# Half of the contraction of two F32 projections in fp32r with remainders, with norm sums as adds and a second output queue

**Profile.** How to read it: one execution, slowest core, us unless ns; L and a number is a source line. 1 busy time by engine, 2 the same in 40 slices (tenths; PEclk the granted TensorE clock), 3 DMA queues, 4 the chain that set the end, 5 groups by cost and what they waited for, 6 DMA issues and landing times.

```text
span 469.1 us, 7458 instructions; the slowest of 8 cores (459.0 to 469.1 us)
## 1 busy us (share of the span) xinstructions
PE 458.2 (98%) x3150; PEld 413.7 (88%) x3150; DVE 274.6 (59%) x400; ACT 240.6 (51%) x357; POOL 53.5 (11%) x51
## 2 busy tenths in 40 slices
PE   8899999999999999999999999999999999999995
PEld 4677888977777789988999999999999999999984
DVE  2750077936211397855232979988665843757672
ACT  4744612563341788864333676766565723541361
POOL 0024320000110222344000000000000000006100
PEclk9988899999999999999988899999999999888889
DMA  7969705820001744446769788989897788677861
GB/s 185 331 224 295 230 9 176 257 99 0 1 0 47 223 132 139 136 136 176 225 199 279 226 250 267 273 269 267 280 273 265 250 266 264 202 216 218 242 210 45
DMA packets 25824, 91.25 MB, mean 195 GB/s; under 512 B 3048, under 2 KB 3320, under 8 KB 25664
## 3 DMA queue, kind: packets, MB, share of 16 engines
q1 hardware_dynamic: 23760, 83.41, 57.6%
q0 software_dynamic: 1888, 7.35, 5.3%
q10 hardware_dynamic: 144, 0.04, 0.0%
HBM read 90.25 MB, written 0.52 MB: 194 GB/s over the span
## 4 chain that ended last, share of the span: by engine, by line
PE 83%; issue 6%; DVE 4%; ACT 3%; DMA 2%; SPq 1%; POOL 0%; POOLq 0%; DVEq 0%
PE PS L478 22%; PE PS L489 16%; PE PS L479 8%; PE PS L455 7%; PE PS L456 7%; PE PS L457 7%; PE PS L482 2%; DMA XRAW<-in_xt 2%; PE PS L737 2%; PE PS L725 1%; DVE WIN L1407 1%; PE PS L637 1%; ACT HIGH L792 1%; PE PS L659 1%; PE PS L481 1%
## 5 line engine op out<-in xcount | busy, mean ns | idle before, releaser
L1075 DVE TENSOR_TENSOR LOW<-RAW,HIGH 128x1024 fp32r<-128x1024 f32 (+2 forms) x110 | 128.7, 1193 | 33.7 <-ACT HIGH L792 33.4
L792 ACT ACTIVATE HIGH<-RAW 128x1024 fp32r<-128x1024 f32 (+2 forms) x110 | 110.9, 1023 | 61.0 <-DMA RAW<-in_w 60.7
L478 PE MATMUL PS<-ACT_A,HIGH 128*128 128x288 f32 x392 | 99.0, 342 | 0.4 <-DVE TMP L1119 0.2
L479 PE MATMUL PS<-ACT_A,LOW 128*128 128x144 f32 x392 | 90.1, 230 | 0.0
L478 PEld LDWEIGHTS PS<-ACT_A,HIGH 128*128 128x128 f32 x392 | 74.1, 189 | 2.0 <-issue 1.9
L479 PEld LDWEIGHTS PS<-ACT_A,LOW 128*128 128x128 f32 x392 | 75.3, 192 | 0.1
L478 PE MATMUL PS<-HID,HIGH 128*128 128x288 f32 x248 | 60.8, 339 | 0.8 <-DVE LOW L1075 0.8
L479 PE MATMUL PS<-HID,LOW 128*128 128x144 f32 x248 | 56.9, 229 | 0.0
L478 PEld LDWEIGHTS PS<-HID,HIGH 128*128 128x128 f32 x248 | 46.6, 188 | 1.1 <-DVE LOW L1075 1.1
L479 PEld LDWEIGHTS PS<-HID,LOW 128*128 128x128 f32 x248 | 47.3, 191 | 0.0
L1258 DVE TENSOR_REDUCE SM<-PS 128x1 f32<-128x384 f32 (+1 forms) x18 | 16.0, 888 | 37.0 <-PE PS L641 29.5
(11 more groups left out here) (258 smaller groups left out, 745.1 us busy)
## 6 DMA issues: line engine op xcount, KB each, us to landing
RAW<-in_w SPq DMA_DIRECT2D x147, 512.0 KB, 4.9
XTOK<-in_xtok POOLq DMA_DIRECT2D x8, 512.0 KB, 7.6
XRAW<-in_xt SPq DMA_DIRECT2D x7, 512.0 KB, 12.2
CONSTR_RAW<-in_constr POOLq DMA_DIRECT2D x1, 1164.0 KB, 10.9
RAW<-in_misc SPq DMA_DIRECT2D x3, 264.0 KB, 11.7
H<-in_xt POOLq DMA_DIRECT2D x1, 576.0 KB, 10.1
XRAW<-in_xt SPq DMA_DIRECT2D x2, 256.0 KB, 5.6
RAW<-in_w SPq DMA_DIRECT2D x2, 256.0 KB, 6.8
```

The costliest lines, as they stand in the source:

```text
L478: pe.matmul(both, high, mv, start=first, stop=False)
L479: ins = pe.matmul(low_o, low, mv[:, 0:T], start=False, stop=False)
L792: return act.activation(dst, src, ACT.Copy, **more)
L1075: return dve.tensor_tensor(dst, src, hi.bitcast(F32), ALU.subtract)
```

**Old kernel.**

- time, median of 3 runs: 470.05 us (469.67 to 470.17)
- the profiled execution: 471.73 us, span of its slowest core 469.1 us
- spans of cores 0-3, granted clock: 468.7 to 469.1 us, 0.942 to 0.943
- spans of cores 4-7, granted clock: 459.0 to 462.8 us, 0.960 to 0.966
- busy on the slowest core: TensorE 458.2 us (98%), VectorE 274.6 (59%), ScalarE 240.6 (51%), GpSimd 53.5 (11%)
- DMA: 91.25 MB, 195 GB/s over the span

**Reference program.**

```python
def first_block(x, p, g_mix, w_in, ...):            # B=1, S=1024, d=1024, one layer
    z = rms_norm(h, g_mix) @ w_in
    y_a, y_b = sliding_window_attention(...) @ w_br_swa, forgetting_attention(...) @ w_br_fox
    gates = sigmoid(gate_logits)
    mixed = gates[0] * y_a + gates[1] * y_b
    h = h + mixed @ w_mix_out                                   # mix, 1024x1024
    u = rms_norm(h, g_mlp)
    h = h + square(relu(u @ w_ff1)) @ w_ff2                     # up, down, 1024x4096
    ple_gate = sigmoid(rms_norm(h, g_ple) @ w_ple_gate)         # embedding gate (ple), 1024x1024
    h = h + ple_gate * (p @ w_ple_proj)
    return rms_norm(h, g_final)

def second_block(x, norm_w, pool_in_w, ...):
    u, gate = split(rms_norm_2(x, norm_w) @ pool_in_w, 2)       # pool0..pool3, 1024x2048
    pooled = trailing means of u (2, 4, 8, 16 frames) - u
    y = (pooled @ group_w + group_b) * scale * silu(gate)       # group0, group1
    return rms_norm_2(x + y @ pool_out_w, final_norm_w)         # out0, out1
```

**Patch.** The first two of the four chunks of mix0, mix1, ple0 and ple1 are split into `HIGH` and `LOW` and multiplied as in the gates; the last two stay plain F32 and add into the same banks. For them the input's blocks 0 to 3 are made in two parts (`MIXS`, `PLES`). A gate slab's partial sums are then added (`low_part` on ScalarE, `add_up` on VectorE), and a mix slab's are added with two adds instead of one. The sum of squares over four blocks is two adds instead of one reduction; the first half's stands three chunks later. `pool2` is copied from PSUM by ScalarE before VectorE scales it. The first half of the output leaves through ScalarE's queue. Several semaphores are merged, which changes no order.

```diff
+HALF_SPLIT = ('mix0', 'mix1', 'ple0', 'ple1')
+SPLIT = FIRST + [c for c, (stage, i) in enumerate(ORDER) if (stage.startswith(SPLIT_STAGES) or stage in HALF_SPLIT and i < 2) and c not in FIRST]
...
+        MIXS = PLES = ACT_A[:, 4:8, :, :]
...
@@ tensor, dense(c)
-                tile, ready = moves[name]
+                tile, ready = HALF_MOVES[name[:-1]] if name in HALF_SPLIT and i < 2 else moves[name]
...
@@ scalar
+                if half == 0 and f"{name}0" in HALF_SPLIT:
+                    for k in range(4):
+                        on.wait_ge(*ready(k))
+                        copy(HALF_MOVES[name][0][:, k, 0, :], H[:, k, :], scale=gain[:, k:k + 1]).then_inc(*half_high.up(name, k))
+                    return
...
+                if name == "fox0":
+                    on.wait_ge(*mixed.of(0))
+                    copy(MIXS[:, :, 0, :], MIX[:, 0:4, :]).then_inc(*half_high.up("mix", 0))
-                if name.startswith(("up", "down")):
+                if name.startswith(("up", "down")) or name in HALF_SPLIT and not name.startswith("mix"):
                     low_part(name)
+                if name == "down0":
+                    split_to(c + AHEAD + 1)
...
+                    if name == "pool2":
+                        on.wait_ge(*last(name))
+                        copy(v[:, :, 0:OWN], PS[:, banks_of(name):banks_of(name) + 4, 0:OWN]).then_inc(*pg_copied.up())
...
+            on.wait_ge(*res_set[0].of())
+            act.dma_start(out[:, 0:512], RES[:, 0:512]).then_inc(*res_out[0].up())
+            on.wait_ge(*res_out[0].of())
@@ vector, reduce(name, half)
-                dve.tensor_reduce(SQR[:, half, which, :], SQ[:, 2 * half + which, :, :].rearrange("p k t -> p t k"), AX.X, ALU.add).then_inc(
-                    *norm_reduced.up(name, half))
+                n = 2 if name == "final" else 1
+                sq = SQ[:, 2 * half:2 * half + n, :, :]
+                dve.tensor_tensor(sq[:, :, 0:2, :], sq[:, :, 0:2, :], sq[:, :, 2:4, :], ALU.add).then_inc(*norm_paired.up(name, half))
+                on.wait_ge(*norm_paired.of(name, half))
+                dve.tensor_tensor(SQR[:, half, 0:n, :], sq[:, :, 0, :], sq[:, :, 1, :], ALU.add).then_inc(*norm_reduced.up(name, half))
...
@@ vector, chunk loop
+                if name == "fox0":
+                    on.wait_ge(*half_high.of("mix", 0))
+                    less(MIXS[:, :, 1, :], MIX[:, 0:4, :], MIXS[:, :, 0, :]).then_inc(*half_low.up("mix", 0))
...
+                    for k in range(4):
+                        on.wait_ge(*half_high.of(to, k))
+                        tile = HALF_MOVES[to][0]
+                        dve.scalar_tensor_tensor(out=tile[:, k, 1, :], in0=H[:, k, :], scalar=gain[:, k:k + 1],
+                                                 in1=tile[:, k, 0, :].bitcast(F32), op0=ALU.mult, op1=ALU.subtract).then_inc(*half_low.up(to, k))
...
@@ vector, end of a mix slab
-                    dve.tensor_tensor(h, h, sums, ALU.add).then_inc(*h_added.up("mix", s))
+                    dve.tensor_tensor(v, h, PS[:, b0:b0 + 4, T:2 * T], ALU.add).then_inc(*mix_part.up(s))
+                    on.wait_ge(*mix_part.of(s))
+                    dve.tensor_tensor(h, v, sums, ALU.add).then_inc(*h_added.up("mix", s))
@@ vector, end of a ple slab
+                    add_up(name)
...
-                        dve.tensor_tensor(v[:, b, :], sums[:, b, :], per_token(ROOT[:, :], 2), ALU.mult).then_inc(*ple_scaled.up(q))
+                        dve.tensor_tensor(v[:, b, :], v[:, b, :], per_token(ROOT[:, :], 2), ALU.mult).then_inc(*ple_scaled.up(q))
@@ sync
-            for half in range(2):
-                on.wait_ge(*res_set[half].of())
-                sp.dma_start(out[:, 512 * half:512 * half + 512], RES[:, 512 * half:512 * half + 512]).then_inc(*res_out.up(half))
-            on.wait_ge(*res_out.all())
+            on.wait_ge(*res_set[1].of())
+            sp.dma_start(out[:, 512:], RES[:, 512:]).then_inc(*res_out[1].up())
+            for half in range(2):
+                on.wait_ge(*res_out[half].of())
```

More of the change, by code:

```diff
@@ L61 @@
 FIRST = [c for pair in zip(MISC, CHUNKS["kb"]) for c in pair]
-SPLIT = FIRST + [c for c, (stage, _) in enumerate(ORDER) if stage.startswith(SPLIT_STAGES) and c not in FIRST]
+HALF_SPLIT = ('mix0', 'mix1', 'ple0', 'ple1')
+SPLIT = FIRST + [c for c, (stage, i) in enumerate(ORDER) if (stage.startswith(SPLIT_STAGES) or stage in HALF_SPLIT and i < 2) and c not in FIRST]
 MISC_W = 264
@@ L285, in build @@
         o_copied = signal("o_copied", o_parts)
-        split_slabs = [(s,) for s in SLABS if s.startswith(SPLIT_STAGES) and not s.startswith("out")]
+        split_slabs = [(s,) for s in SLABS if s.startswith(SPLIT_STAGES) and not s.startswith("out") or s in HALF_SPLIT and not s.startswith("mix")]
         slab_part, slab_sum = signal("slab_part", split_slabs), signal("slab_sum", split_slabs)
@@ L295, in build @@
         mix_gated = signal("mix_gated", [("swa",), (0,), (1,)])
-        mixed = signal("mixed", halves)
+        mixed, mix_part = signal("mixed", halves), signal("mix_part", halves)
         quarters = [(q,) for q in range(4)]
@@ L300, in build @@
         a_high, a_low = signal("a_high", split_keys), signal("a_low", split_keys)
-        input_set = signal("input_set", [(n, k) for n in ("ple", "pool") for k in range(KT_D)])
+        half_keys = [(n, k) for n, k in [('mix', 0), ('ple', 0), ('ple', 1), ('ple', 2), ('ple', 3)]]
+        half_high, half_low = signal("half_high", half_keys), signal("half_low", half_keys)
+        input_set = signal("input_set", [(n, k) for n in ("ple", "pool") for k in range(4 if f"{n}0" in HALF_SPLIT else 0, KT_D)])
         squares = [(n, i) for n in ("mlp", "ple") for i in range(2)] + [(n, i) for i in range(2) for n in ("final", "pool")]
-        norm_reduced = signal("norm_reduced", squares)
+        sums = [(n, i) for n in ("mlp", "ple", "final") for i in range(2)]
+        norm_paired, norm_reduced = signal("norm_paired", sums), signal("norm_reduced", sums)
         norm_squared = signal("norm_squared", squares + [("out", 0), ("out", 1)])
-        norm_kept = signal("norm_kept")
         norm_sum = signal("norm_sum", [(n,) for n in NORMS if n != "pool"])
@@ L312, in build @@
         ple_scaled, ple_opened, ple_gated = (signal(n, quarters) for n in ("ple_scaled", "ple_opened", "ple_gated"))
-        root_kept, gains_set, x2_set, pool_scale, root_squared, pool_mean = (signal(n) for n in ("root_kept", "gains_set", "x2_set", "pool_scale", "root_squared", "pool_mean"))
+        gains_set = signal("gains_set")
+        pool_norm = signal("pool_norm", [(n,) for n in ("kept", "squared", "root", "mean", "scale")])
+        gp_step = signal("gp_step", [(n,) for n in ("two", "four", "mean", "pooled", "x2", "gated", "set")])
         x2_gained = signal("x2_gained", halves)
         u_scaled, u_masked = signal("u_scaled", halves), signal("u_masked", halves)
-        win_dve, win_pool = signal("win_dve", [(i,) for i in range(4)]), signal("win_pool", [(i,) for i in range(2)])
-        mean_dve, mean_pool, pooled_pool = (signal(n) for n in ("mean_dve", "mean_pool", "pooled_pool"))
+        win_dve = signal("win_dve", [(i,) for i in range(4)] + [("mean",)])
+        pg_copied = signal("pg_copied")
         pg_scaled, pg_opened = signal("pg_scaled", halves), signal("pg_opened", halves)
-        pg_gated, pg_set, pg_block = signal("pg_gated"), signal("pg_set"), signal("pg_block", [(k,) for k in range(4, 8)])
+        pg_block = signal("pg_block", [(k,) for k in range(4, 8)])
         y_high, y_low = (signal(n, [(k,) for k in range(KT_D)]) for n in ("y_high", "y_low"))
@@ L322, in build @@
             signal(n) for n in ("out_summed", "out_meaned", "out_rooted", "out_gained"))
-        res_set, res_out = [signal(f"res_set{i}") for i in range(2)], landing("res_out", halves)
+        res_set, res_out = [signal(f"res_set{i}") for i in range(2)], [landing(f"res_out{i}") for i in range(2)]
         w_v, xt_v, xtok_v = A["w"], A["xt"].rearrange("(k p) t -> k p t", p=P), A["xtok"].rearrange("(t p) d -> t p d", p=P)
@@ L395, in build @@
             elif name.startswith("group"):
-                moves[name] = PO, lambda k: made.of("pooled", 1) if k // 4 else pooled_pool.of()
+                moves[name] = PO, lambda k: made.of("pooled", 1) if k // 4 else gp_step.of("pooled")
             else:
                 moves[name] = None, lambda k: y_low.of(k)
+        HALF_MOVES = {"mix": (MIXS, lambda k: half_low.of("mix", 0)), "ple": (PLES, lambda k: half_low.of("ple", k)),
+                      "pool": (POOLS, lambda k: half_low.of("pool", k))}
         FIRST_AFTER_NORM = {"up0": "mlp", "ple0": "ple", "pool0": "final"}
@@ L411, in read_out @@
                 return out_gained.of() if half == 0 else res_set[1].of()
-            if name.startswith(SPLIT_STAGES):
+            if name.startswith(SPLIT_STAGES) or name in HALF_SPLIT and not name.startswith("mix"):
                 return slab_sum.of(name)
@@ L421, in read_out @@
```

(68 more changed lines are left out.)

4 lines of the change are left out of this document (3 added, 1 removed).

**Estimate beforehand.** TensorE was taken to bound the kernel, through product pace and granted clock. Savings of 1.9 us (pairs), 1.3 us (clock) and 0.4 us (output queues), with added work covered, summed to -3.6 us: 466.5 us, range 463.0 to 470.2.

**Effect.** The kernel now needs 1.0% more time.

The changed kernel took 475.26 us (median of 4, 474.37 to 477.02) against 470.11 us (median of 4, 469.67 to 470.69): a ratio of 1.0105, 95% interval 1.0081 to 1.013. It is slower, by 5 us. The experiments ran on two other chips, where in most executions, those of the kernel before too, one die or both show a granted clock of 0.94 or less, so their times are given as the mean span of the cores of dies at full clock, that is with all four cores over 0.975.

The account below looks back on a forecast made before the run.

Parts of the forecast that it names:

- The longer chains were held to be covered: Mix and gate: VectorE has room (1.5 of 9.2 us busy in mix); next slab's first products, some 4 us, cover added work.
- The added chain had been put at 1.5 us: Behind the second gate half: longer chain of about 1.5 us, which might leave TensorE waiting at the pool stage.
- The clock was forecast to rise: Mix and gate: full clock in all 128 products would give 7 us; a quarter of the further 5 us taken, 1.3 us.
- A pair was said to save 0.03 us at the low clock: Mix and gate: 64 products become fp32r pairs, each 0.03 us cheaper while the clock is held down, 1.9 us less.
- The 0.263 us: Pace of one fp32r pair at clock 0.81, read as 4.2/16, against 0.298 us for a plain F32 product.
- The pace of plain F32 at full clock: Core 5, part of the mix stage: 40 products in 9.5 us, 0.24 us each, so both forms cost the same.
- the 3.2 us forecast for the two: Mix and gate: 1.9 us from cheaper pairs at low clock and 1.3 us from the clock staying up part of the time.
- The output queues were to save 0.4 us: Output: halves left in one queue, 0.82 us for two issues; leaving apart, they save 0.4 us.
- The way named as the one to a slower kernel: Low clock stays and TensorE waits for inputs at the pool stage and down-to-gate edge: 471.5 us; slower by over 0.2%, chance 0.12.

**Why the prediction was wrong.**

The forecast was 3.6 us faster; the kernel became 5 us slower. The main cause: what the pairs need (a pair is one instruction of `HIGH` over 288 columns and one of `LOW` over 144) was made too late, and put TensorE, which had hardly waited in these stages, into waits of 7.3 us in sum on core 0, with periods of 3 to 7 us at half clock behind them. From the last product of fox1 to the last of group, mean of the eight cores, TensorE stood still for 7.6 us instead of 1.0, and was busy for only 0.9 us less. Variants of the changed kernel were run on a second chip, and it and one variant on a third; both chips grant these stages full clock. There the measure is the mean span of the cores on dies at full clock, 456.4 and 456.7 us for the kernel before. Each against the kernel before on its own chip, the change as it is lost 8.7 us; with VectorE's work merely put into another order 3.5 us; with TensorE kept busy through the waits 7.0 us; with pairs in the mix alone 2.1 us, with pairs in the gate alone 5.8 us. With no pairs at all and everything else of the change kept, nothing was lost (455.3 against 456.4 us).

**The longer chains were held to be covered.** This step failed. The argument was that VectorE has room (1.5 of 9.2 us busy in mix) and that the next slab's first products, 4 us on ready inputs, cover what is added. Both looked at load, not at who stands ahead of whom. It held at mix1 to up0, where two cores waited, for 0.3 and 0.6 us. At three other places it did not:

- *Start of mix.* The two slabs before it, fox0 and fox1, end in the chain gate, add, and mix0 had needed only that of fox0, done 2.2 us before fox1's last product in the kernel before. The last operation of that chain, core 0, kernel before; the first product of mix0 starts at 243.02:

```profile
240.09 0.76 DVE L1356 TENSOR_TENSOR MIX<-MIX,TMP 128x576 f32<-128x576 f32 x1
```

  Now VectorE makes the weight remainders of mix0 first (2.36 us), then that chain, then comes a copy by ScalarE and a subtraction. Core 0, timeline of the kernel after:

```profile
236.82 1.99 ACT L804 ACTIVATE HIGH<-RAW 128x1024 fp32r<-128x1024 f32 x2
237.90 2.36 DVE L1103 TENSOR_TENSOR LOW<-RAW,HIGH 128x1024 fp32r<-128x1024 f32 x2 [0.56 <-ACT HIGH L804]
240.17 0.75 DVE L1390 TENSOR_TENSOR TMP<-PS,GT 128x576 f32<-128x576 f32 x1
240.96 0.76 DVE L1393 TENSOR_TENSOR MIX<-MIX,TMP 128x576 f32<-128x576 f32 x1
241.75 0.68 ACT L804 ACTIVATE ACT_A<-MIX 128x576 fp32r<-128x576 f32 x1 [2.94 <-DVE MIX L1393]
...
242.47 0.76 DVE L1103 TENSOR_TENSOR ACT_A<-MIX,ACT_A 128x576 fp32r<-128x576 f32 x1 [0.75 <-ACT ACT_A L804]
```

  fox1 had ended at 240.76 us; the first pair starts at 243.33. With the chain put ahead of the second weight remainder, mix took 16.0 us on a chip with full clock, where the full change took 20.5 and plain F32 15.7; 2.6 us came back in up and down, where up0 then waited for its own input remainder. The Trainium skill, TensorE: Matmul & The Clock Gate, section "Architectural detail: the array is 16× 32×32, not 1× 128×128", says that ScalarE and VectorE run their queues strictly first in, first out; the traces agree: VectorE's operations stand in the order in which the program gives them, and another order of the same work took 4.5 us off this stage.

- *The gate's norm.* The weight remainder of ple1 stands ahead of the last sum of squares in VectorE's queue, and it waits for ScalarE's half of the split:

```profile
394.74 1.99 ACT L804 ACTIVATE HIGH<-RAW 128x1024 fp32r<-128x1024 f32 x2
...
395.82 1.23 DVE L1103 TENSOR_TENSOR LOW<-RAW,HIGH 128x1024 fp32r<-128x1024 f32 x1 [2.92 <-ACT HIGH L804]
396.96 0.45 DVE L1172 TENSOR_TENSOR SQ<-SQ 128x288 f32<-128x288 f32 x1
397.45 0.31 DVE L1174 TENSOR_TENSOR SQR<-SQ 128x144 f32<-128x144 f32 x1
```

  TensorE goes on at 397.81 us, 1.88 us late. VectorE is idle for 2.92 us just before: it had room, and it did not help. The two adds are shorter than the old reduction (0.76 against 1.13 us), and end 8.0 us behind the last down product, where the reduction had ended 6.2 us behind it.

- *Block 4 of pool0.* The added chain had been put at 1.5 us. It is longer, since ScalarE's copy of the low sums queues behind what it still has to do for the slab before. The last gate product is in at 409.8 us, and:

```profile
409.10 0.67 ACT L847 ACTIVATE SQ<-H 128x576 f32<-128x576 f32 x1
409.67 1.31 ACT L1069 ACTIVATE SQ<-H,VEC 128x144 f32<-128x144 f32 x4
410.89 1.32 ACT L804 ACTIVATE X<-H,VEC 128x144 f32<-128x144 f32 x4
412.11 0.63 ACT L804 ACTIVATE TMP<-PS 128x576 f32<-128x576 f32 x1
...
412.84 0.76 DVE L1147 TENSOR_TENSOR TMP<-PS,TMP 128x576 f32<-128x576 f32 x1 [0.57 <-ACT TMP L804]
413.64 0.83 DVE L1422 TENSOR_TENSOR TMP<-TMP,ROOT 128x288 f32<-128x288 f32 x2
```

  The scaling of ple1, which before began as soon as the last product was in, now starts 3.9 us after it. Pool0's first 16 products cover all but 1.94 us of the chain. Reordering VectorE left 2.3 us here on a chip with full clock; whether ScalarE's own order is the rest was not tried.

**The clock was forecast to rise, and the fall below it was not seen.** It did rise: 0.81 or near it lasted 64.5 to 70.5 us instead of some 94 us on three cores of the first die. But behind the new waits it fell to 0.50, a level that the kernel before never has between 225 and 450 us. A pair then takes 0.45 us. With the waits filled with products whose sums are not used, that level was gone on all eight cores, and the mean span was 1.7 us shorter. The Trainium skill, TensorE: Matmul & The Clock Gate, section "🔬 Part 1: The HAM clock gate (the "warmup" mystery)", says that the throttled clock is the default state and that activity releases it; the periods at 0.50 behind stands of TensorE, and their absence where the stands were filled, agree.

**A pair was said to save 0.03 us at the low clock.** The term was nearly twice too large. The 0.263 us came from a count of 32 instructions in 4.2 us, whose first and last reach over the edge. From start to start, fifteen pairs of that same stretch take 4.21 us, 0.281 each, against 0.298 us for a plain product. Core 0, kernel before:

```profile
262.15 0.38 PE L478 MATMUL PS<-ACT_A,HIGH 128*128 128x288 f32 x1
...
266.36 0.37 PE L478 MATMUL PS<-ACT_A,HIGH 128*128 128x288 f32 x1
```

So 64 products save some 1.1 us and not 1.9. The pace of plain F32 at full clock had been read on core 5 from 252.5 to 262.0 us, taken for a part of its mix; less than half of that stretch is mix, the rest is pairs of up0:

```profile
252.31 4.82 PE L489 MATMUL PS<-MIX,RAW 128*128 128x144 f32 x38
256.87 0.39 PE L478 MATMUL PS<-ACT_A,HIGH 128*128 128x288 f32 x1
```

The number holds by luck of the mixture: at full clock both forms take 0.24 to 0.25 us. On the two cores of the first chip whose mix had no half clock, that stage grew by only 0.5 and 0.6 us although they waited 2.5 and 2.0 us: the pairs with the higher clock returned 1.4 to 2.0 us there. So the gain was real, and smaller than the waits. An estimate for the first chip: the periods at 0.50 lasted 5.4 us on the mean core, and where the clock would have been 0.81 or 1.00 that costs some 2.3 us; TensorE was busy for 0.9 us less in spite of it, so pairs and higher clock together returned some 3 us, close to the 3.2 us forecast for the two, with less from the pairs and more from the clock.

**The output queues were to save 0.4 us.** They saved nothing that the trace shows: both halves leave together, and from there to the end of the span it is 3.5 us, where it had been 3.2 us from the first issue. The stage out to the end is 0.6 us shorter on the mean core, but TensorE is busy there for 0.7 us less, at a mean clock of 0.89 instead of 0.86. Core 0, after:

```profile
469.05 0.38 ACTq L1095 DMA_DIRECT2D out<-RES  x1
469.07 0.35 SPq L1607 DMA_DIRECT2D out<-RES  x1
```

The way named as the one to a slower kernel, a longer chain behind the second gate half with the low clock staying, was one of the three places, and the 471.5 us given for it left out the start of mix, the weight remainder ahead of the gate's norm and the half clock. What stays open: how far another order would have cut the loss on the first chip, since the experiments ran on chips that grant more clock, and the reordered kernel on another of them than the change as it is.

**What to carry to other kernels.**

When TensorE is 98% busy and never waits, a change that gives another engine work must be checked by order and not by load: list, for each place where TensorE takes a new input, what stands ahead of its producer in that engine's queue, and put preparation of later weights behind it. A wait of 2 us can cost more than 2 us, as the half clock behind the waits showed (1.7 us in all on the mean core of the third chip). And a form of product that is only cheaper at a throttled clock is worth what the chip throttles, which differed from chip to chip.

**What the runs showed of the hardware that was not expected.**

- The same stages ran at different clocks on different chips: plain F32 in mix at 0.81 on all eight cores of the first chip (240 to 250 us, kernel before), and at 1.00 on all eight cores of the second (kernel without pairs). The Trainium skill, TensorE: Matmul & The Clock Gate, section "🔬 Part 1: The HAM clock gate (the "warmup" mystery)", states that dense matmuls on three cores of a die bring the whole die to 13/16 of the clock. The first chip agrees for plain F32 (0.81) but not for the long stretch of pairs in up and down, 1.00 for over 100 us on all eight cores (270 to 380 us, kernel before), and the second chip shows 1.00 for both; the measurement decides. The form alone does not settle it either: from 30 to 60 us core 0 of the first chip ran fp32r products of up to 512 columns at 0.82.
- A stand of 1.9 to 2.8 us was followed by 3 us, sometimes 6 to 7 us, at 0.50, though not behind each stand: in mix on the first chip two of eight cores were spared. The shortest stand seen with such a period behind it is 1.6 us (ahead of up0, core 0, pairs in the gate alone), and on the third chip core 6 stood for 2.8 us ahead of mix0 and shows none.
- One product of plain F32 over 144 columns and the fp32r pair of 288 and 144 columns take the same time at full clock, 0.245 and 0.246 us; at 0.81 they take 0.298 and 0.281 us.
